# Half-chunk signals, another order at a job's end, and gates that travel with the rows in an expert stage

### What is the reference?

```python
def _moe(h, w_router, w1, w3, w2):
    logits = (h @ w_router).astype(f32)
    top_v, top_i = lax.top_k(logits, TOP_K)            # 2 of 8
    gw = jax.nn.softmax(top_v, axis=-1)
    gate = jnp.sum(jax.nn.one_hot(top_i, N_EXPERTS, dtype=f32) * gw[..., None], axis=-2)
    y = jnp.zeros(h.shape, f32)
    for e in range(N_EXPERTS):
        y = y + gate[..., e:e + 1] * _swiglu(h, w1[e], w3[e], w2[e]).astype(f32)
    return y.astype(h.dtype)
...
    res = res + ffn
    return _rmsnorm(res, final_norm_g)[:, N_META:]
```

### Which lines change?

- `mhalf_used` counts half chunks where `mchunk_used` counted chunks. ScalarE splits a chunk in two operations of 1024 columns, the first after the first half of the chunk that held the buffers, and runs Silu behind them.
- At a job's end TensorE does the first half of the last but one down block, the turn of the last block, the next job's row transposes, and then the rest.
- The third chunk's split moves from the last step of a job (and from ahead of the loop) to the top of the next; the table load moves out of the loop.
- Rows in `h_slots` are 1028 wide and carry the gate in column 1024; a job's result is scaled by that column when it is copied out of PSUM.
- The results are added to the residual by indirect DMAs that accumulate, and the fold's matrix holds ones. The scatter of the rows now goes in two rounds, each waited for.

```diff
+ROW = D + 4
-        GATHER_AFTER = NC - 3
+        GATHER_AFTER = last_chunk(NFB - 2, "w2") - 1
 # TensorE
...
-                    ins.then_inc(mchunk_used, 1)
+                        if i % 2:
+                            ins.then_inc(mhalf_used, 1)
...
-            def down(j, fb):
+            def down(j, fb, halves=(0, 1)):
                 pe.wait_ge(ev("turn_split"), 7 * j + fb + 1)
-                for half in range(2):
+                for half in halves:
...
-                    ins.then_inc(mchunk_used, 1)
+                        ins.then_inc(mhalf_used, 1)
...
-                    if fb:
+                    if 0 < fb < NFB - 1:
                         down(j, fb - 1)
+                down(j, NFB - 2, (0,))
                 turn(j, NFB - 1)
                 turn_rows(j)
+                down(j, NFB - 2, (1,))
                 down(j, NFB - 1)
 # GpSimd
...
-            for i in range(4):
-                g.indirect_dma_start(h_slots.rearrange("j p d -> (j p) d"),
-                                     bass.IndirectOffsetOnAxis(ap=ints[:, 10 + i:11 + i], axis=0),
-                                     htok[:, i % 2, :], None).then_inc(ev("rows_sent"), 16)
+            pool.wait_ge(ev("gates"), 1)
+            for c in range(2):
+                step(g.tensor_copy(rows_out[:, :, D], gates[c]))
+                for t in range(RT):
+                    g.indirect_dma_start(h_slots.rearrange("j p d -> (j p) d"),
+                                         bass.IndirectOffsetOnAxis(ap=ints[:, 10 + 2 * c + t:11 + 2 * c + t], axis=0),
+                                         rows_out[:, t, :], None).then_inc(ev("rows_sent"), 16)
+                pool.wait_ge(ev("rows_sent"), 32 * c + 32)
...
+            g.dma_start(h_rows[:, D:D + 1], h_slots[0, :, D:D + 1]).then_inc(ev("gate_loaded"), 16)
+            pool.wait_ge(ev("gate_loaded"), 16)
+            g.tensor_tensor(slot_gate, h_rows[:, D:D + 1], onesF[:, 0:1], ALU.mult).then_inc(ev("gate_ready"), 1)
+            pool.wait_ge(ev("gate_ready"), 1)
             with pool.Fori(0, n_jobs - 1) as j:
...
-                pool.sem_inc(ev("y_buffer_free"), 1)
+                g.tensor_tensor(slot_gate, h_rows[:, D:D + 1], onesF[:, 0:1], ALU.mult).then_inc(ev("gate_ready"), 1)
+                pool.wait_ge(ev("gate_ready"), j + 2)
...
-            for i in range(4):
-                g.indirect_dma_start(y_rows[i], None, y_slots.rearrange("j p d -> (j p) d"),
-                                     bass.IndirectOffsetOnAxis(ap=ints[:, 14 + i:15 + i], axis=0)
-                                     ).then_inc(ev("y_returned"), 16)
-            pool.wait_ge(ev("y_returned"), 16 * 4)
-            for i in range(4):
-                c, t = i // 2, i % 2
-                step(g.tensor_scalar(y_rows[i], y_rows[i], gates[c][:, t:t + 1], None, ALU.mult))
-                step(g.tensor_tensor(racc[:, t, :], racc[:, t, :], y_rows[i], ALU.add))
+            for c in range(2):
+                for t in range(RT):
+                    g.indirect_dma_start(racc[:, t, :], None, y_slots.rearrange("j p d -> (j p) d"),
+                                         bass.IndirectOffsetOnAxis(ap=ints[:, 14 + 2 * c + t:15 + 2 * c + t], axis=0),
+                                         compute_op=ALU.add).then_inc(ev("y_returned"), 16)
+                pool.wait_ge(ev("y_returned"), 32 * c + 32)
             pool.sem_inc(ev("combined"), 1)
 # ScalarE
...
-            def split_hi(j, m):
-                act.wait_ge(mslot_full[m % MRING], 16 * ((NC // MRING) * j + m // MRING + 1))
-                copy(w_hi[:, m % SPLITS, :], mslot(m)).then_inc(ev("split_hi"), 1)
+            def split_hi(j, m, halves=(0, 1)):
+                if 0 in halves:
+                    act.wait_ge(mslot_full[m % MRING], 16 * ((NC // MRING) * j + m // MRING + 1))
+                for half in halves:
+                    w = slice(half * HALF // 2, (half + 1) * HALF // 2)
+                    copy(w_hi[:, m % SPLITS, w], mslot(m)[:, w]).then_inc(ev("split_hi"), 1)
...
+            nc.scalar.preload_act_table_set("silu_and_others")
             with act.Fori(0, n_jobs) as j:
-                nc.scalar.preload_act_table_set("silu_and_others")
+                split_hi(j, SPLITS - 1)
                 for c in range(NC):
-                    act.wait_ge(mchunk_used, NC * j + c + 1)
+                    if c < NC - 1:
+                        act.wait_ge(mhalf_used, 2 * NC * j + 2 * c + 1)
+                        split_hi(j, c + SPLITS, (0,))
+                    act.wait_ge(mhalf_used, 2 * NC * j + 2 * c + 2)
                     if c == GATHER_AFTER:
                         turn_hi(j, NFB - 1)
-                    if c == NC - 1:
-                        act.wait_ge(ev("y_buffer_free"), j + 1)
-                        copy(ysb[:, 0:512], bank[6][:, :]).then_inc(ev("y_evac"), 1)
+                    if c < NC - 1:
+                        split_hi(j, c + SPLITS, (1,))
+                    else:
+                        act.wait_ge(ev("gate_ready"), j + 1)
+                        nc.scalar.activation(ysb[:, 0:512], bank[6][:, :], ACT.Copy, scale=slot_gate
+                                             ).then_inc(ev("y_evac"), 1)
                     if c in silu_after:
...
-                    split_hi(j, c + SPLITS)
 # VectorE
...
             with dve.Fori(0, n_jobs) as j:
+                split_lo(j, SPLITS - 1)
                 for c in range(NC):
...
-                        v.tensor_copy(ysb[:, 512:D], bank[7][:, :]).then_inc(ev("y_evac"), 1)
+                        v.tensor_scalar(ysb[:, 512:D], bank[7][:, :], slot_gate, None, ALU.mult).then_inc(ev("y_evac"), 1)
...
-                    split_lo(j, c + SPLITS)
+                    if c < NC - 1:
+                        split_lo(j, c + SPLITS)
```

More of the change, by code:

```diff
@@ L123, in build @@
         mhT = cut(region["hT"], 0, KD, SEQ)
-        htok = cut(region["cosT"], 0, RT, D)
         g_ffn_b, g_fin_b = cut(region["sinT"], 0, D), cut(region["sinT"], D, D)
@@ L148, in build @@
         e1, g_e = cut(attn, 0, 2, 512), cut(region["hT"], 1024, 2, 512)
[L149 to L155, removed]
+        h_rows = cut(attn, 1024, ROW)
+        sel, scat_t, scat = cut(attn, 2052, RT, P), cut(attn, 2308, RT, P), cut(attn, 2052, SEQ)
+        slot_gate = cut(attn, 2692, 1)
+        rows_out = cut(region["cosT"], 0, RT, ROW)
+        htok = rows_out[:, :, 0:D]
+        zeros = cut(attn, 2176, ROW // 2)
+        h_slots = nc.dram_tensor("h_slots", (BLOCKS, P, ROW), F32, kind="Internal").ap()
         y_slots = nc.dram_tensor("y_slots", (BLOCKS, P, D), F32, kind="Internal").ap()
@@ L205, in build @@
         mslot_full = [ctx.enter_context(nc.semaphore(f"expert_slot_full{s}")) for s in range(MRING)]
-        mchunk_used = ctx.enter_context(nc.semaphore("expert_chunk_used"))
+        mhalf_used = ctx.enter_context(nc.semaphore("expert_half_chunk_used"))
         groups = {}
@@ L851, in _ @@
                     up(j, fb, "w3")
-                    if fb:
+                    if 0 < fb < NFB - 1:
                         down(j, fb - 1)
+                down(j, NFB - 2, (0,))
                 turn(j, NFB - 1)
                 turn_rows(j)
+                down(j, NFB - 2, (1,))
                 down(j, NFB - 1)
-            pe.wait_ge(ev("selg_ready"), 1)
+            pe.wait_ge(ev("scat_t_ready"), 1)
             for t in range(RT):
-                ins = nc.tensor.transpose(bank[5][:, P * t:P * t + P], selg[:, t, :], ident)
+                ins = nc.tensor.transpose(bank[5][:, P * t:P * t + P], scat_t[:, t, :], ident)
             ins.then_inc(ev("scat_turned"), 1)
@@ L884, in clear @@
             def clear(slots, j):
+                half = slots.shape[2] // 2
                 sp.dma_start(slots[j, :, :].rearrange("p (h d) -> p h d", h=2),
-                             zeros.unsqueeze(1).to_broadcast([P, 2, 512])).then_inc(ev("slots_zeroed"), 16)
+                             zeros[:, 0:half].unsqueeze(1).to_broadcast([P, 2, half])).then_inc(ev("slots_zeroed"), 16)
             def stream(i):
@@ L1042, in _ @@
             before, jobs = sm(184, 8), sm(195, 1)
[L1043 to L1046, removed]
+            expert_at, spill_at = cut(attn, 2612, NE), cut(attn, 2620, NE)
+            row_of, spill, picked = (cut(attn, 2628 + 16 * i, RT, NE) for i in range(3))
+            rows, y_at, last_at = cut(attn, 2676, 2, RT), cut(attn, 2680, 4), cut(attn, 2684, 4)
+            first_last, not_last = cut(attn, 2688, 1), cut(attn, 2696, 4)
             step(g.tensor_scalar(expert_at, expert_iota, float(P), None, ALU.mult))
@@ L1059, in _ @@
                 step(g.tensor_copy(rows[:, c, :], picked[:, :, 0]))
-            rows = cut(attn, 2672, 4)
+            rows = cut(attn, 2676, 4)
             step(g.tensor_copy(ints[:, 10:14], rows))
             pool.wait_ge(ev("htok"), RT)
-            for i in range(4):
-                g.indirect_dma_start(h_slots.rearrange("j p d -> (j p) d"),
```

(47 more changed lines are left out.)

### What does the profiler show before the change?

One profiled execution on the slowest core, in us unless ns is written; L12 is line 12 of the kernel. 1 busy time (PEld: TensorE's weight loads), 2 busy tenths in 40 slices (PEclk: granted clock), 3 DMA queues, 4 the chain that ended last, 5 costly groups with the idle time before them and its releaser, 6 DMA issues.

```text
span 1622.5 us, 21050 instructions
## 1 busy us (share of the span) xinstructions
PE 1550.4 (96%) x7530; PEld 1248.2 (77%) x7530; DVE 1235.8 (76%) x1298; ACT 925.8 (57%) x898; POOL 224.3 (14%) x241
## 2 busy tenths in 40 slices
PE   7999989999899998999999999999999999999896
PEld 5646779999865756888887887887887887887684
DVE  5877448544467624888888888888888888888987
ACT  1315334334211434777777777777777777777675
POOL 4454000300044303500000000000000000002800
PEclk9999899999999988999999999999999999999998
DMA  8301247853630107999999999999999999999990
GB/s 279 140 0 53 58 142 251 308 166 122 225 118 22 52 27 264 397 377 369 393 375 358 394 375 353 395 378 360 394 375 360 391 378 357 393 377 353 378 376 29
DMA packets 210570, 442.56 MB, mean 273 GB/s; under 512 B 13571, under 2 KB 40777, under 8 KB 210521
## 3 DMA queue, kind: packets, MB, share of 16 engines
q1 hardware_dynamic: 203832, 427.42, 72.5%
q0 software_dynamic: 3168, 11.54, 1.8%
q10 hardware_dynamic: 3520, 2.95, 0.7%
HBM read 426.15 MB, written 15.73 MB: 272 GB/s over the span
## 4 chain that ended last, share of the span: by engine, by line
PE 89%; DVE 5%; ACT 3%; issue 2%; POOL 1%; DMA 0%; DVEq 0%; ACTq 0%; POOLq 0%
PE bank L400 87%; DVE weights_lo L1819 2%; PE bank L816 1%; ACT weights_hi L1134 1%; DVE expert_gT_lo L1888 0%; PE bank L563 0%; DMA late_region<-in_x 0%; ACT late_region L1134 0%; PE bank L747 0%; DVE rstd L1469 0%; DVE rstd L1466 0%; DVE rstd L1465 0%; ACT rstd_first L1138 0%; DVE small L1648 0%; ACT rstd_first L1139 0%
## 5 line engine op out<-in xcount | busy, mean ns | idle before, releaser
L1819 DVE TENSOR_TENSOR weights_lo<-weight_ring,weights_hi 128x2048 fp32r<-128x2048 f32 x339 | 785.2, 2320 | 142.6 <-ACT weights_hi L1134 142.4
L1134 ACT ACTIVATE weights_hi<-weight_ring 128x2048 fp32r<-128x2048 f32 x339 | 650.2, 1918 | 192.0 <-PE bank L400 191.9
L400 PE MATMUL bank<-weights_hi,expert_hT_hi 128*128 128x512 f32 x896 | 354.9, 396 | 4.3 <-DVE weights_lo L1819 2.1
L400 PE MATMUL bank<-weights_hi,expert_hT_lo 128*128 128x512 f32 x896 | 349.9, 391 | 0.0
L400 PE MATMUL bank<-weights_lo,expert_hT_hi 128*128 128x512 f32 x896 | 349.3, 390 | 0.0
L400 PEld LDWEIGHTS bank<-weights_hi,expert_hT_hi 128*128 128x128 f32 x896 | 168.3, 188 | 41.3 <-DVE weights_lo L1819 6.1
L400 PEld LDWEIGHTS bank<-weights_hi,expert_hT_lo 128*128 128x128 f32 x896 | 168.3, 188 | 35.8
L400 PEld LDWEIGHTS bank<-weights_lo,expert_hT_hi 128*128 128x128 f32 x896 | 168.6, 188 | 33.5
L400 PE MATMUL bank<-weights_hi,expert_gT_hi 128*128 128x512 f32 x448 | 175.7, 392 | 10.2 <-DVE expert_gT_lo L1888 9.4
L400 PE MATMUL bank<-weights_hi,expert_gT_lo 128*128 128x512 f32 x448 | 174.6, 390 | 0.0
L400 PE MATMUL bank<-weights_lo,expert_gT_hi 128*128 128x512 f32 x448 | 174.5, 389 | 0.0
(11 more groups left out here) (325 smaller groups left out, 1749.2 us busy)
## 6 DMA issues: line engine op xcount, KB each, us to landing
weight_ring<-in_moe_w SPq DMA_DIRECT2D x336, 1024.0 KB, 6.6
weight_ring<-in_dense_w SPq DMA_DIRECT2D x32, 1024.0 KB, 6.1
weight_ring<-in_w_in SPq DMA_DIRECT2D x8, 2048.0 KB, 12.7
weight_ring<-in_w_out SPq DMA_DIRECT2D x4, 2048.0 KB, 8.0
h_slots<-attn_temps SPq DMA_DIRECT2D x12, 512.0 KB, 8.2
attn_temps<-h_slots POOLq DMA_DIRECT2D x7, 512.0 KB, 6.3
y_slots<-hT POOLq DMA_DIRECT2D x7, 512.0 KB, 5.6
y_slots<-attn_temps SPq DMA_DIRECT2D x5, 512.0 KB, 8.0
```

Source lines behind the costliest of these rows:

```text
L400: return nc.tensor.matmul(o, lhsT, rhs, start=start, stop=stop)
L1134: return nc.scalar.activation(dst, src, ACT.Copy)
L1819: v.tensor_tensor(w_lo[:, m % SPLITS, :], mslot(m), w_hi[:, m % SPLITS, :].bitcast(F32), ALU.subtract).then_inc(ev("split_lo"), 1)
```

### What were the times without the change?

| what | value |
|---|---|
| time, median of 3 runs | 1626.12 us (1625.7 to 1626.61) |
| profiled execution | 1623.99 us, span 1622.5 us |
| TensorE matmul busy | 1550.4 us, 96% of the span |
| VectorE busy | 1235.8 us, 76% |
| ScalarE busy | 925.8 us, 57% |
| GpSimd busy | 224.3 us, 14% |
| bytes moved by DMA | 442.56 MB, mean 273 GB/s |
| chain that ended last | PE 89%, DVE 5%, ACT 3%, issue 2%, POOL 1% |

### What was expected?

The prediction took TensorE as the bound in the expert stage. Its terms, 7.5 + 5 + 1.3 - 0.5 = 13.3 us, came off 1626.1 us to give 1612.8 us, range 1608 to 1619.

### Did it help?

New time over old: 0.9868, so faster.

The changed kernel takes 1604.86 us (median of four runs, 1603.2 to 1607.03) beside 1626.36 us for the old one on the same chip: ratio 0.9868, interval 0.9851 to 0.9886, some 21.5 us less.

A forecast was written before the change was run, and what follows sets the result against it.

The forecast's parts named there:

- three places: Where TensorE idles or the end can move: a job's end, 7.5 us; the old combine, 5 us; the tail, 1.3 us.
- the wait at a job's end: TensorE waits for ScalarE and VectorE to split the last transposed block; the new order was to save 7.5 us.
- the half signals: Signals per half chunk: no time gained in mid-job, where TensorE never idles; two ScalarE operations per chunk use idle time.
- What the new order lays behind the transposes: At a job's end: half a chunk of down matmuls, 12 or 2.7 us, covering a wait of about 1 us.
- The combine: Eight GpSimd operations on whole rows stretch VectorE's splits and starve TensorE; accumulating DMAs take that arithmetic away, 5 us saved.
- 26 missing matmuls: Matmuls TensorE fell short by during the old combine, 162 for 181 and 242 for 249, priced at 5.8 us.
- The tail: After the last job, a split of an unused chunk, 1.90 us, delays the fold matmuls; removing it gains 1.3 us.
- The 0.5 us taken off for the split at a job's top: Loss allowed for the chunk split moved to a job's top: 0.5 us in all.
- 0.2 us to spare: Slack the forecast counted for the chunk split moved to a job's top: about 0.2 us.
- The way to the slower side: Split at a job's top plus second gate wait stall TensorE 2.5 us in eight jobs: 1633 us; slower 0.05.

### Why was the prediction wrong?

The forecast took 13.3 us off the old time; 21.5 us were measured. Its three places were right; its prices for the wait and for the tail were too low, one gain was put at nothing, and a loss that it took off did not come.

- **The main cause of the gain is the wait at a job's end, which is gone, and it was the term mis-sized most.** At a job's end TensorE waited until ScalarE and VectorE had split the last turned block. The forecast priced this by the idle time in the list of waits, about 8 us, and took 7.5 us. From the start of the next job's row transposes to the first down matmul, the step fell from 2.02 to 0.80 us: 1.22 us a job where the list had 0.97, and 9.8 us for eight jobs. The Trainium skill, "Perfetto Trace Analysis", section "Tensor Engine Instruction (MATMUL, LD_WEIGHTS)", says that the profiled time of a TensorE instruction has an estimated end and is a model. The trace agrees: records of 0.39 us start 0.227 us apart, and the transposes' records last 1.04 us where the next matmul can start after 0.80.
- **What takes that wait away is the order.** With the old order put back, and all else as changed, the kernel took 1614.43 us beside 1604.86, 0.85 us of the wait came back at every job's end, and the job period went from 118.55 to 119.43 us. With ScalarE waiting for whole chunks and the new order kept, the period stayed at 118.54 us. So the half signals give the loop nothing beside the new order; the forecast said so for mid-job. What the new order lays behind the transposes is 12 matmuls, as the forecast counted, but they are a whole chunk and not half of one: a block of six chunks runs as 72 matmuls in the trace, so a chunk is 12 and not 24.
- **A gain put at nothing: 1.7 us.** In the old kernel seven of the eight jobs stalled for 0.25 us at their fourth chunk, in no listed wait of TensorE's. The fourth chunk's split stood behind a table load of 1.28 us on ScalarE; the first job, whose load had ended 2.8 us before that split started, had no stall. The change moves that load out of the loop, which the forecast gave no price. None of the kernels with the load outside stalls there, whether the old order, whole-chunk signals or the third chunk's old split place was put back. The load is thus the likely cause, but no run put it back by itself. With the wait this makes 11.5 us: the job period fell from 120.02 to 118.55 us.
- **The combine: 5 us forecast, 5.4 us in the traces.** (The 26 missing matmuls of the forecast are 5.7 us at its own pitch, not 5.8.) The last job period was 6.3 us over the others and is 0.9 over them. With the eight GpSimd operations of the combine put back, and its results gathered again, the kernel took 1609.27 us, and VectorE's splits beside them took 3.15 us on average where 2.29 is usual. The Trainium skill, "SBUF — State Buffer", section "Who interferes with whom", says that a VectorE instruction with two SBUF inputs contends with a GpSimd instruction that reads SBUF; the split is such an instruction. The trace agrees for GpSimd's adds: each split that started during one took 3.9 to 4.5 us and ended 2.15 us after the add, while splits wholly beside a GpSimd multiply, which reads SBUF too, kept 2.28 us. What the forecast left out is that the accumulating DMAs cost something: ScalarE waited for weights, up to 2.0 us at a time, and TensorE lost the 0.9 us.
- **The tail: 1.3 us forecast, 3.1 us measured.** The forecast counted only the delay of the fold, the eight matmuls that add the last job's rows; this delay came to 1.5 us. The other 1.6 us are TensorE's clock: after 2.7 us without work the old fold began at a granted 0.50 (1.2 GHz), after 1.2 us the new one ran at 1.00 (2.4 GHz), and its eight matmuls took 3.70 us instead of 5.29. With the unused split put back at the job's end the fold took 6.71 us, and the tail was 4.7 us longer, in one execution. The half signals matter here: without them the tail was 2.6 us longer, as VectorE's last split, and so the fold, came later.
- **The 0.5 us taken off for the split at a job's top did not come.** The forecast gave that split 0.2 us to spare, which no run shows. In the loop no wait at that place is listed, and with the split put back at the end of the job before, the period is the same 118.55 us. The way to the slower side, a wait of 2.5 us there in every job, does not occur.

The misses are 2.3 us for the wait, 1.7 for the table load's place, 0.4 for the combine, 1.8 for the tail and 0.5 for the split: 6.7 us, and 13.3 + 6.7 = 20.0 us. Less 1.3 us by which the expert stage began later in the profiled execution, that is the 18.7 us between the spans. That 1.3 us arose ahead of all changed arithmetic: in 100 to 200 us the mean granted clock was 0.85, and 0.90 before; in the four other changed kernels the stage began anywhere from 636.0 to 640.3 us. The difference of the medians is 2.8 us larger than that of the spans, because the profiled executions lay 2.4 us under and 0.45 us over their medians.

### What carries over to other kernels?

Price a stall of TensorE by the distance between the starts of its matmuls, against their usual pitch, and by the period of the loop, not by the idle time that is left between records. Where a result has to pass two other engines before TensorE can go on, lay matmuls that are ready behind the transposes: with the old order and early signals this kernel took 1614.43 us, with the new order and late signals 1607.04. And count a short stall ahead of a last group of matmuls with the clock that it may cost them.

### What did the runs show of the hardware?

- What the clock took of the tail differed with the idle time ahead of the fold, though not evenly. After 1.2 us of idle all eight fold matmuls were at 1.00, in three kernels, and took 3.70 us; after 2.15 us the first was at 1.00 and the next four or five were not, 5.40 us; after 2.7 us the first three or four were at 0.50, 5.29 us; after 2.9 us seven of eight, 6.71 us.
- A split of VectorE's that starts during a GpSimd add, both with two inputs in SBUF, ends 2.15 to 2.16 us after the add does: eight of eight in the two kernels with the arithmetic. Beside GpSimd's multiplies, which read one tile and a column, splits kept 2.28 us unless they ran into the next add's start (up to 3.12 us). The multiplies themselves took 3.9 to 6.9 us.
- The accumulating DMAs hold the queues longer for the same bytes. Of the queues in 1470 to 1520 us (packets, MB, share of 16 engines), first the kernel with gathers and GpSimd arithmetic:

```profile
q0 software_dynamic: 720, 2.62, 13.3%
```

and the changed kernel:

```profile
q0 software_dynamic: 720, 2.62, 23.6%
```

  In that time the weights came at 14.73 MB where they came at 16.73, and these waits show in 1500 to 1525 us of the changed kernel:

```profile
ACT weights_hi L1141 <- DMA weight_ring<-in_moe_w: 6.1, 6, 2.0
...
PE bank L402 <- DVE weights_lo L1834: 0.6, 1, 0.6
```

- The same GpSimd arithmetic cost 6.3 us in the old kernel and 4.0 us in the changed one. A likely reason is that the half signals let each split start sooner, and so bear a longer one; that was not tried by itself.
